# Modulation columns on VectorE: 40 of 48 units leave TensorE in a two-layer diffusion step

## The edit

Forty units become `adv` units: their weights lie in the stream with output columns on the partitions (two groups of 128 columns, 1024 products each), and VectorE multiplies them by a copy of `silu(cond)` on all partitions and sums along the row, straight into `modc`. Twelve of them lie in the first input projection, 28 in the dense stage. The steps of attention have none left. The copy of the conditioning (1 MB) is loaded twice and put through SiLU on ScalarE. Slots of `wh` and `wl` are counted apart from slots of `raw`. The dense loop is written out, and the rows of its output gate (`gate_rows(1)`) move from before the first block to before the last.

```diff
+DENSE_ADV = (0,) + (3,) * 8 + (4, 0)
-ADA_STEPS = ((1, 1, 1, 1, 2), (1, 1, 1, 1, 0))
     for l in range(L):
-        units += [("in", l, u) for u in range(8)]
-        units += ada[l]
+        for u in range(8):
+            units.append(("in", l, u))
+            if l == 0 and 1 <= u < 7:
+                units += [next(rest), next(rest)]
...
+                for kind, u in (("gate", b), ("up", b), ("down", b - 1)):
+                    units.append((kind, l, u))
+                    units += [next(rest) for _ in range((n_adv + 2) // 3 if kind == "gate" else n_adv // 3)]
...
+            def column_sums(l, u, cbc, spare):
+                n = unit_no["adv", l, u]
+                k = adv_no[n]
+                dve.wait_ge(raw_landed[n % RING], 16 * (n // RING + 1))
+                for j in range(2):
+                    for a in range(2):
+                        q = 4 * k + 2 * j + a
+                        if q:
+                            dve.wait_ge(adv_step, q)
+                        v.scalar_tensor_tensor(out=spare[:, :], in0=raw[n % RING][:, j * D:(j + 1) * D], scalar=1.0, in1=cbc[:, a, :],
+                                               op0=ALU.mult, op1=ALU.mult, accum_out=modc[:, l, 2 * u + j, a:a + 1]).then_inc(adv_step, 1)
+                dve.wait_ge(adv_step, 4 * k + 4)
+                dve.nop().then_inc(adv_done, 1)
...
                 norm_low(l, "pre_a")
+                if l == 0:
+                    dve.wait_ge(cbc_ready, 1)
+                    for u in range(8, 12):
+                        column_sums(0, u, cbc_in, junk_in)
                 for c in range(4, 8):
...
+                    if l == 0:
+                        column_sums(0, c + 8, cbc_in, junk_in)
+                if l == 0:
+                    for u in range(16, 20):
+                        column_sums(0, u, cbc_in, junk_in)
+                    add_bias(0, FIRST, 20)
...
-                with dve.Fori(0, nb - 1) as i:
-                    dve.wait_ge(sg_ready, 4 + i * 2)
-                    products(l, ("body", l), i, 1)
-                    add_down(l, ("body", l), i, 1, range(2 * NT))
-                    low_hidden(l, i, 1)
+                for blk in range(1, N_BLK):
+                    for _ in range(DENSE_ADV[blk]):
+                        column_sums(*next(left), cbc_ff, junk_ff)
+                    if blk == N_BLK - 1:
+                        add_bias(0, 20, 24)
+                        add_bias(1, 0, 24)
+                        gate_column(1)
+                        gate_rows(1)
+                    products(blk)
+                    add_down(blk - 1, range(2 * NT))
+                    low_hidden(blk)
...
             def dense():
-                gate_rows(1)
...
+                hidden(0, 0)
+                for blk in range(1, N_BLK):
+                    if blk == N_BLK - 1:
+                        gate_rows(1)
+                    hidden(0, blk)
+                    down(0, blk - 1)
+                down(0, N_BLK - 1)
...
             def attention(l):
                 for s in range(len(steps)):
                     scores(s)
-                    if turn is not None:
-                        ada_turn(turn)
-                        turn = None
                     if s >= 2:
                         values(s - 2)
-                    count = ADA_STEPS[l][s % NT]
-                    if count:
-                        ada(n)
...
                     if s:
                         turn_probs(s - 1)
```

More of the change, by code:

```diff
@@ L67, in plan_units @@
     units = [("ada", 0, u) for u in range(FIRST)]
-    ada = [[("ada", 0, u) for u in range(8, 24)] + [("ada", 1, u) for u in range(8)],
-           [("ada", 1, u) for u in range(8, 24)]]
+    rest = iter([("adv", 0, u) for u in range(FIRST, 24)] + [("adv", 1, u) for u in range(24)])
     for l in range(L):
-        units += [("in", l, u) for u in range(8)]
-        units += ada[l]
+        for u in range(8):
+            units.append(("in", l, u))
+            if l == 0 and 1 <= u < 7:
+                units += [next(rest), next(rest)]
         units += [("dft", l, 0)]
@@ L77, in plan_units @@
             for b in range(1, N_BLK):
-                units += [("gate", l, b), ("up", l, b), ("down", l, b - 1)]
+                n_adv = DENSE_ADV[b]
+                for kind, u in (("gate", b), ("up", b), ("down", b - 1)):
+                    units.append((kind, l, u))
+                    units += [next(rest) for _ in range((n_adv + 2) // 3 if kind == "gate" else n_adv // 3)]
             units += [("down", l, N_BLK - 1)]
@@ L133, in build @@
     N_STATIC = unit_no["lower", 1, 0]
-    split_no = list(itertools.accumulate((u[0] != "ada" for u in units), initial=0))
+    split_no = list(itertools.accumulate((u[0] not in ("ada", "adv") for u in units), initial=0))
+    split_units = [n for n, u in enumerate(units) if u[0] not in ("ada", "adv")]
+    adv_no = list(itertools.accumulate((u[0] == "adv" for u in units), initial=0))
+    S_STATIC = split_no[N_STATIC]
     with ExitStack() as ctx:
@@ L184, in build @@
         k_low = at("k_low", [128, H, T + PAST], F32R, m_off + 20480)
+        cbc_in = at("cbc_in", [128, 2, D], F32, m_off + 32768)
+        junk_in = at("junk_in", [128, D], F32, m_off + 45056)
+        cbc_ff = at("cbc_ff", [128, 2, D], F32, m_off + 15360)
         z_h = at("z_h", [128, NT, G, 256], F32R, m_off + 10240)
@@ L305, in wide_bank, with w_slot @@
             return ps[:, b * BANK:b * BANK + T]
+        def w_slot(n):
+            return split_no[n] % RING
         def qk_high(l):
-            n = unit_no["in", l, 5] % RING
+            n = w_slot(unit_no["in", l, 5])
             return tuple(w[n][:, :].rearrange("p (h n) -> p h n", h=H) for w in (wh, wl))
@@ L683, in proj_out, with hidden, down @@
                                 last.then_inc(sums_used, 1)
-            def hidden(l, key, n0, i, slots, k):
-                for part, name in enumerate(("gate", "up")):
-                    if key[0] == "first" and part == 0:
+            def hidden(l, blk):
+                for name in ("gate", "up"):
+                    if blk == 0 and name == "gate":
                         continue
-                    pe.wait_ge(wl_ready, split_no[n0] + part + 1 + i * k)
+                    n = unit_no[name, l, blk]
+                    pe.wait_ge(wl_ready, split_no[n] + 1)
                     for j in range(2):
                         b = 2 * j
-                        fill((key, name, j), b)
+                        fill((name, blk, j), b)
                         three([bank(b, 0, HALF), bank(b + 1, 0, HALF)],
                               lambda w, kk, j=j: w[:, kk * COLS + j * 128:kk * COLS + j * 128 + 128],
[L696 to L701, removed]
+                              [(0, HALF), (HALF, T)], w_slot(n), range(KC)).then_inc(bank_full[b], 1)
+            def down(l, blk):
+                n = unit_no["down", l, blk]
+                pe.wait_ge(wl_ready, split_no[n] + 1)
+                pe.wait_ge(hid_ready, 2 * (blk + 1))
                 for t in range(NT):
@@ L714, in dense @@
             def dense():
-                l, nb = 0, N_BLK
-                gate_rows(1)
[L717 to L725, removed]
+                hidden(0, 0)
[5 more added lines that the diff above has]
+                down(0, N_BLK - 1)
             def turn_rows(key, to, j, b):
@@ L895, in _ @@
                 proj_out(l)
-                first = first_products(unit_no["gate", 0, 0], [(("first", 0), "gate", j) for j in range(2)])
+                first = first_products(unit_no["gate", 0, 0], [("gate", 0, j) for j in range(2)])
                 turn_norm(l, "pre_f", first if l == 0 else router_products)
@@ L924, in multiplied @@
             elif kind == "down":
-                full(eng, (("body", l) if u < nb - 1 else ("last", l), "down", 2 * NT - 1), u)
+                full(eng, ("down", u, 2 * NT - 1))
             else:
-                full(eng, (("body", l) if u else ("first", l), kind, 1), u - 1)
+                full(eng, (kind, u, 1))
         def free(ins, key):
@@ L939, in _, with unit @@
             sp.dma_start(list_d, dram["no_list"]).then_inc(list_clear, 16)
-            def unit(n, i=0, k=0, slot=None):
+            def unit(n):
                 s = n % RING
[L943 to L950, removed]
+                if n >= RING:
+                    kind = units[n - RING][0]
+                    if kind == "ada":
+                        multiplied(sp, n - RING)
+                    elif kind == "adv":
+                        sp.wait_ge(adv_done, adv_no[n - RING] + 1)
+                    else:
+                        sp.wait_ge(wl_ready, split_no[n - RING] + 1)
+                sp.dma_start(raw[s][:, :], dram["stream"][n]).then_inc(raw_landed[s], 16)
             def expert(e, turn):
@@ L965, in _ @@
                 first = unit_no["in", l, 0]
-                while n < first + RING + 1:
+                while n <= unit_no["in", l, 2 if l == 0 else 3]:
```

(133 more changed lines are left out.)

82 lines of the change are left out of this document (33 added, 49 removed).

## The computation

```python
mod = silu(cond) @ w_ada[l] + b_ada[l]            # cond (2, 1024), w_ada[l] (1024, 6144)
sh_a, sc_a, gt_a, sh_f, sc_f, gt_f = split(mod, 6)
hn = rms_norm(x, g) * (1 + sc_a) + sh_a
q, k, v, f = split(hn @ w_in[l])                  # input projection
x = x + gt_a * rms_norm(concat(attention(q, k, v), fourier(f)) @ w_out[l], g)
hn = rms_norm(x, g) * (1 + sc_f) + sh_f
ff = (silu(hn @ w_gate) * (hn @ w_up)) @ w_down   # layer 0: dense, 2816 wide
                                                  # layer 1: top 2 of 8 experts
x = x + gt_f * rms_norm(ff, g)
```

## Where the time went without the edit

| what | before |
|---|---|
| time, median of 3 (lowest to highest) | 1793.96 us (1793.16 to 1797.27) |
| span of the profiled execution | 1787.1 us |
| TensorE matmul / weight load busy | 1592.3 us (89%) / 1378.7 us (77%) |
| VectorE / ScalarE / GpSimd busy | 758.8 / 648.5 / 469.0 us |
| chain that ended last | TensorE 74%, VectorE 10%, DMA 5%, ScalarE 4% |

### Profiler output for the unedited kernel

One profiled execution on the slowest core, in us unless ns is written; L12 is line 12 of the kernel. 1 busy time (PEld: TensorE's weight loads), 2 busy tenths in 40 slices (PEclk: granted clock), 3 DMA queues, 4 the chain that ended last, 5 costly groups with the idle time before them and its releaser, 6 DMA issues.

```text
span 1787.1 us, 23974 instructions
## 1 busy us (share of the span) xinstructions
PE 1592.3 (89%) x9555; PEld 1378.7 (77%) x9556; DVE 758.8 (42%) x1087; ACT 648.5 (36%) x877; POOL 469.0 (26%) x361
## 2 busy tenths in 40 slices
PE   6999899989999999999699988988578998898991
PEld 3997668879999999998598866867466887686781
DVE  2206665161222222222612666433766554754742
ACT  4311444251111111122531245324356444644631
POOL 0330235354333333333542034430521010010003
PEclk9999999989999999999799999996789999999996
DMA  9320674214222222222032144201578675876834
GB/s 360 120 72 21 213 257 160 71 46 175 74 70 70 70 70 70 70 70 70 24 112 71 60 166 166 95 24 60 209 263 304 219 232 175 297 236 192 302 119 143
DMA packets 41990, 250.20 MB, mean 140 GB/s; under 512 B 4992, under 2 KB 7168, under 8 KB 15904
## 3 DMA queue, kind: packets, MB, share of 16 engines
q1 hardware_dynamic: 34912, 224.57, 35.6%
q0 software_dynamic: 6256, 21.56, 4.4%
q10 hardware_dynamic: 720, 2.62, 0.4%
HBM read 229.33 MB, written 19.46 MB: 139 GB/s over the span
## 4 chain that ended last, share of the span: by engine, by line
PE 74%; DVE 10%; DMA 5%; ACT 4%; issue 3%; POOL 3%; SPq 0%; POOLq 0%; DVEq 0%; ACTq 0%
PE ps L400 27%; PE ps L806 12%; PE ps L709 8%; PE ps L824 5%; PE ps L676 5%; DMA raw<-stream 3%; PE ps L505 3%; DVE wl L1892 3%; PE ps L538 2%; DVE smn L1619 2%; ACT wh L1443 2%; PE ps L549 2%; PE ps L413 1%; DVE probs L1635 1%; PE ps L625 1%
## 5 line engine op out<-in xcount | busy, mean ns | idle before, releaser
L1036 POOL TENSOR_TENSOR wl<-raw,wh 128x2048 fp32r<-128x2048 f32 x57 | 263.4, 4630 | 494.7 <-ACT wh L1224 476.1
L806 PE MATMUL ps<-wh,xg 128*128 128x512 f32 x768 | 255.1, 404 | 24.5 <-issue 16.3
L1892 DVE TENSOR_TENSOR wl<-raw,wh 128x2048 fp32r<-128x2048 f32 x96 | 219.9, 2292 | 125.1 <-ACT wh L1443 121.5
L400 PE MATMUL ps<-hn_h,wh 128*128 128x320 f32 x1088 | 253.0, 314 | 14.0 <-ACTq L1425 8.4
L400 PE MATMUL ps<-hn_l,wh 128*128 128x320 f32 x1088 | 249.4, 311 | 0.0
L400 PE MATMUL ps<-hn_h,wl 128*128 128x320 f32 x1088 | 249.2, 310 | 0.0
L1443 ACT CAST wh<-raw 128x2048 fp32r<-128x2048 f32 x96 | 183.1, 1910 | 99.8 <-PE ps L824 33.0
L400 PEld LDWEIGHTS ps<-hn_h,wh 128*128 128x128 f32 x1088 | 182.9, 190 | 19.4 <-ACTq L1425 11.0
L806 PEld LDWEIGHTS ps<-wh,xg 128*128 128x128 f32 x768 | 148.9, 194 | 59.7 <-issue 24.5
L400 PEld LDWEIGHTS ps<-hn_l,wh 128*128 128x128 f32 x1088 | 183.7, 189 | 0.0
L400 PEld LDWEIGHTS ps<-hn_h,wl 128*128 128x128 f32 x1088 | 183.2, 189 | 0.0
(11 more groups left out here) (265 smaller groups left out, 2773.8 us busy)
## 6 DMA issues: line engine op xcount, KB each, us to landing
raw<-stream SPq DMA_DIRECT2D x203, 1024.0 KB, 4.9
sum_d<-zero POOLq DMA_DIRECT2D x7, 512.0 KB, 5.8
x<-x SPq DMA_DIRECT2D x5, 512.0 KB, 10.2
hn_d<-hrow ACTq DMA_DIRECT2D x5, 512.0 KB, 2.6
eacc<-sum_d SPq DMA_DIRECT2D x5, 512.0 KB, 5.5
y<-x SPq DMA_DIRECT2D x5, 512.0 KB, 2.6
hn_d<-zero POOLq DMA_DIRECT2D x2, 512.0 KB, 9.7
consts<-consts SPq DMA_DIRECT2D x1, 968.5 KB, 4.8
```

The lines of the kernel that those rows point to most:

```text
L400: last = mm(o, w_of(hi[sl], k), xp[:, k, xc[0]:xc[1]], start=(k == 0 and hi is wh and xp is hn_h), stop=(k == KC - 1 and hi is wl))
L806: last = mm(bank(b + st, 0, 512), xg[h][:, kk, part, st * 128:(st + 1) * 128], w[:, k * 512:(k + 1) * 512], start=(kk == 0 and i == 0), st ...
L1036: nc.gpsimd.tensor_tensor(wl[s][:, :], raw[s][:, :], wh[s][:, :].bitcast(F32), ALU.subtract).then_inc(wl_ready, 1)
L1892: v.tensor_tensor(wl[s][:, :], raw[s][:, :], wh[s][:, :].bitcast(F32), ALU.subtract).then_inc(wl_ready, 1)
```

## Timing with the edit

Run time went up by 1.6%.

The changed kernel takes 1820.9 us (median; 1819.0 to 1823.7) against 1793.6 us before: a ratio of 1.0159, with a 95% interval of 1.014 to 1.0179. It is slower by about 27 us where 14 us less was forecast. The profiled execution spans 1820.1 us in place of 1787.1.

A forecast was written before the change was run, and what follows sets the result against it. The prediction took TensorE to bound the dense stage and first projection, and a TensorE-VectorE chain to bound attention. From 1794 us it took 21 off and put 7 on: 1780 us, range 1763 to 1801.

The forecast's parts named there:

- TensorE bounds the dense stage and the first projection: Dense stage and first input projection: TensorE is the bound, busy 304.60 of 313 us and 43.99 of 44 us.
- 16.5 us of new and 10 us of old VectorE work in a block of 41 us: Dense stage: three new units a block, 16.5 us on VectorE, fit beside about 10 us of old work into 41 us.
- 1.29 us forecast: VectorE's new sums: 1024 elements take about 1.29 us, from 885 ns for 640 elements and 351 ns for 128.
- some 4 us of the sums in the first projection stick out before the rotary part: First projection: twelve units, 66 us on VectorE, where about 70 are left before the rotary part; some 4 us may stick out.
- attention loses 21 us: Attention without modulation units: 14 us off layer 0's context steps, 5 us off 32 other steps, about 2 us off layer 1's context pairs.
- the strongest way to the other side: Attention: TensorE works less, its granted clock falls; 1 us for each of 36 steps gives about 1815 us; slower overall had 0.17.
- 6.6 us in place of 10.13: Layer 0 attention, context step and the next: 6.6 us without units instead of 10.13, saving 3.5 us for each of four heads.
- the moved gate rows cost 3 us: Last block of the dense stage: the gate rows now wait for VectorE, costing about 3 us.
- 21 us off and 7 on: Whole kernel: 21 us saved in attention, 7 us added by the projection's sums (some 4) and the gate rows (about 3).

## Review

### Why the prediction was wrong

**The main cause.** The change is slower because VectorE's new sums, with two inputs in on-chip memory, stand still while GpSimd subtracts, also with two inputs from there (the low parts of the weights, 4.64 us each). A sum takes 1.22 us alone; 33 of the 160 started during a subtraction, and they took 5.2 to 5.6 us (two of them 4.0 and 4.8) and ended 1.07 to 1.09 us after it. In the dense stage 112 sums took 2.235 us on average, (2.235 - 1.226) x 112 = 113 us too much; in the projection 48 sums took 1.723 us, 24 us too much. With GpSimd only writing zeros in those two stages, the low parts left out, every sum took 1.22 us and the kernel 1787.7 us in place of 1820.9. With 27 subtractions of the dense stage given to VectorE, 62 us of additional work there, every sum of that stage took 1.23 us at most, and the span from the first to the last down product was 424.9 us in place of 439.2.

The Trainium skill states this in the page "SBUF — State Buffer", section "Who interferes with whom": a VectorE instruction with two SBUF inputs contends with a GpSimd instruction that reads SBUF, not with one that only writes it, and whoever comes first keeps the port while the other blocks. The traces agree on each part: a sum was blocked for the rest of a 4.64 us subtraction, a subtraction that started during a sum took up to 5.42 us, and beside a write a sum took 1.228 us at most.

**That TensorE bounds the dense stage and the first projection: right before, no longer after.** The forecast added up 16.5 us of new and 10 us of old VectorE work in a block of 41 us (42.9 measured) and concluded that it fits. The size of one sum was good (1.29 us forecast; 1.22 and 0.08 to read the sum out). What failed is the step that took this size, read from attention, where GpSimd subtracts nothing, into stretches in which GpSimd subtracts. Each meeting costs about 4.2 us, and there are three, on average, in each of the nine blocks that have sums: about 12.5 us of standing still come on top. Even with them VectorE's work of a block adds up to some 38 us, an estimate from 12 sums of 1.30 us, the 10 us of old work and the 12.5, and VectorE was busy 249 of 313 us. What broke is the order: in VectorE's program the product with the up half and the adding of the down banks come behind the sums, and some sums had to wait for a load besides. TensorE's down products then stood idle for 21.4 us in all until VectorE had added a bank; before the change, and with GpSimd only writing, they never did.

**That some 4 us of the sums in the first projection stick out before the rotary part: 15.3 us did.** The first rotary product came at 150.6 us in place of 135.3. With GpSimd only writing it came at 136.2, and at 135.3 with the unread products besides, so without the blocking 0 to 1 us stick out. The blocking travels through the rings of slots, as the changed kernel's chain shows (start us, us, what): a late sum, a load that waited for its slot, ScalarE's and GpSimd's split of a weight unit, the next load and ScalarE's part of its split, and only then ScalarE empties the banks (`fT`) that the rotary products wait for.

```profile
119.95 5.54 DVE junk_in L1566 x2
...
127.20 7.78 DMA raw<-stream
...
135.00 1.92 ACT wh L1203
...
136.99 4.98 POOL wl L1024
...
141.98 4.76 DMA raw<-stream
...
146.77 1.90 ACT wh L1203
148.67 0.60 ACT fT L1308
...
150.59 10.01 PE ps L510 x16
```

**That attention loses 21 us: it lost 4 (6.3 less in layer 0, 2.3 more in layer 1).** The reading of the chain was right: the modulation units did stand on it in the context steps. The sum, however, put the clock at nothing and kept it as the strongest way to the other side, at 1 us for each of 36 steps. That route came true: with the modulation products gone, TensorE was busy 71 of 102 us in place of 96 of 108, and its granted clock fell from 0.97 to 0.82 in layer 0 and from 0.93 to 0.81 in layer 1; 1.0 is 2.4 GHz and stretches at 0.5 are 1.2 GHz. There a score product took 2.12 in place of 1.20 us. With 256 unread matmul records put back into each layer's attention the clock was 0.98 and 0.96, and the attentions took 94.1 and 95.5 us, which is 13.9 and 3.6 us less than before the change: 17.5 of the 21 us were there to be had. In the same way the context step and the step behind it, forecast at 6.6 us in place of 10.13, took 6.98 us with the unread products in and GpSimd only writing. The price was too high: measured were (101.7 + 101.4 - 94.1 - 95.5) / 32 = 0.4 us a full step, and 0.7 us with GpSimd only writing, where the attentions took 104.5 and 105.0 us without the unread products and 94.2 each with them. So the clock took back most of what attention was to save, or all of it, but did not make the kernel slower by itself: with GpSimd only writing, at the low clock, the kernel took 0.9976 of the time before. The Trainium skill, page "TensorE: Matmul & The Clock Gate", section "What's actually happening", says that the throttled state is the default and activity releases it; the run that adds activity and gets faster agrees.

**That the moved gate rows cost 3 us: about 4.** With GpSimd only writing and the unread products in, the down products still span 426.5 us in place of 417.3, while the blocks are as long as before (42.95 and 42.89 us). In the last block TensorE waits 3.0 us for ScalarE and VectorE (from the end of the down products at 785.51 to 788.53) and then forms the rows for 5.5 us. The stretch ahead of the dense stage is 5.1 us shorter in exchange.

**The sum.** Forecast: 21 us off and 7 on. Measured in the profiled runs: 4.0 us off in the attentions, 15.3 on ahead of the first rotary product and 2.9 behind it, 21.9 on from the first to the last down product and 2.6 off ahead of them; with 0.5 off elsewhere that is the 33 us of span. Of the 15.3 and the 21.9 us, 14.4 and 12.7 went when GpSimd only wrote; most of what is left of the 21.9 is the gate rows.

### What to carry to other kernels

Ahead of moving work to an idle VectorE, list what GpSimd does in the same stretch: where both read two operands from on-chip memory, price each meeting at what is left of the GpSimd instruction, and not only at VectorE's own time. Do not add up an engine's free time alone: ask what lies behind the new work in its program, and who waits for it. And where TensorE is not the bound, taking matmuls away can cost as much as it saves: look at the granted clock of the stretch after the change before counting the saving.

### What the runs showed of the hardware that was not expected

- A VectorE sum of 1024 floats in each partition (`scalar_tensor_tensor`, two fp32 inputs, with the sum read out) took 1.22 + 0.08 us alone, and 4.0 to 5.6 us when it met a GpSimd subtraction of 2048 floats in each partition; GpSimd hardly suffered in turn (4.75 us on average in place of 4.63).
- A GpSimd instruction that only writes (1.81 us for 2048 floats in each partition) did not slow the sums: 1.228 us was the longest of 160.
- With TensorE busy about 70% of a stretch, in short pieces, its granted clock was 0.82; with 256 small matmul records more in the same stage, TensorE busy 80% of it, it was 0.98, and the stage was 7% shorter.
